# Softmax heads combined unscaled, sigmoid and silu in one piece each, and a new order of VectorE at the output projection, the seam and the router

## The edit

- The f and q projections of layer 0 are copied out of PSUM as they are. After all four f units one step (gates) takes sigmoid(-f) and sigmoid(f) over the whole of f, and after the last q unit and softmax head one step (silu) takes silu(q) in two pieces. VectorE's scaling of the gates (fk) follows at the q units.
- A softmax head is combined as p0 + p1 * (-lam * sum0 / sum1), without the division by sum0; the head norm that follows takes 1/sum0 into its root: the sums of squares are multiplied by its square, and the inverse root by it.
- The step "out" (TensorE's product) is split from "norm" (ScalarE, VectorE and GpSimd), and the first transposes of the output projection (oT) come ahead of the third and fourth product and norm.
- At the seam and the end, TensorE forms the last expert's rows (P) as steps of the list, in two pairs of banks, and the order of the additions changes.
- At the router VectorE takes the low part of the first gathered rows ahead of the weights, and the table of blocks (eid, slot) comes behind the low parts of the first gate piece.

The moved lines of the router are shortened in the diff.

```diff
@@ -142,14 +142,14 @@
                 stats, dT, fk = [], [], []
                 if n and before[2] in ("dq", "dk"):
                     stats, dT = [(k, *before[1:]) for k in ("sum", "stage")], [("dT", *before[1:])]
-                elif n and before[2] == "f":
-                    fk = [("fk", l, before[3])]
+                elif unit[2] == "q":
+                    fk = ([("gates", l)] if unit[3] == 0 else []) + [("fk", l, unit[3])]
                 if n < 6:
                     steps += stats + (halves[unit] if unit[3] == NT - 1 else [unit]) + dT
                 else:
                     steps += (stats[:1] + [halves[unit][0], da[2 * (n - 6)]] + stats[1:] + fk + [unit] + dT
                               + da[2 * n - 11:2 * n - 10])
-            steps.append(("cum", l))
+            steps += [("silu", l), ("cum", l)]
             fill = [h for u in units[20:] for h in halves[u]]
             weighted = [("gw", *u[1:]) for u in units[24:]]
             steps += levels[0] + levels[1]
@@ -160,7 +160,8 @@
             dS = [("dS", l, i) for i in range(NT - 1)]
             out = [("out", l, i) for i in range(NT)]
             steps += [fill.pop(0)] + last + [fill.pop(0), ("inter", l), fill.pop(0)] + weighted[0:2]
-            steps += [dS[0], dS[1], out[0], fill.pop(0), dS[2], out[1], fill.pop(0)] + weighted[2:4]
+            norm = [("norm", l, i) for i in range(NT)]
+            steps += [dS[0], dS[1], out[0], fill.pop(0), norm[0], dS[2], out[1], fill.pop(0), norm[1]] + weighted[2:4]
         else:
             steps += ([("alpha", l)] + units[4:6] + [("alpha2", l), units[6]] + halves[units[7]] + [units[8], ("fx", l)]
                       + units[9:11] + halves[units[11]] + [("cum", l)])
@@ -179,10 +180,10 @@
                 elif n == 10:
                     steps += [halves[unit][0], ("dS", l, 0), unit] + weighted(n - 1) + [("dS", l, 1)]
                 else:
-                    steps += [halves[unit][0], ("dS", l, 2), ("out", l, 0), unit] + weighted(n - 1) + [("out", l, 1)]
-            steps += weighted(len(rest) - 1)
-        out, oT, wo = ([(*k, i) for i in range(NT)] for k in (("out", l), ("oT", l), ("wo", l, 0)))
-        steps += [out[2], oT[0], out[3], oT[1], wo[0], oT[2], wo[1], oT[3], wo[2], wo[3]]
+                    steps += ([halves[unit][0], ("dS", l, 2), ("out", l, 0), unit] + weighted(n - 1)
+                              + [("norm", l, 0), ("out", l, 1)] + weighted(n) + [("norm", l, 1)])
+        out, norm, oT, wo = ([(*k, i) for i in range(NT)] for k in (("out", l), ("norm", l), ("oT", l), ("wo", l, 0)))
+        steps += [oT[0], out[2], oT[1], norm[2], out[3], norm[3], wo[0], oT[2], wo[1], oT[3], wo[2], wo[3]]
         n = 2 * l + 1
         hs, xTs, routes = ([(*k, i) for i in range(NT)] for k in (("h", n), ("xT", l), ("route", l)))
         wo = [("wo", l, 1, i) for i in range(NT)]
@@ -199,8 +200,8 @@
             return [stat[0], stat[1], h[0], h[1], hT[0], *own, halves[0], hT[1], stat[2], h[2], u[0], hT[2], stat[3],
                     h[3], u[1], hT[3], u[2], halves[3], u[3]]
         p = [("p", n, i) for i in range(NT)]
-        return [x[0], x[1], own[0], p[0], p[1], own[1], stat[0], h[0], own[2], own[3], x[2], hT[0], stat[1], halves[0],
-                h[1], p[2], x[3], hT[1], stat[2], u[0], p[3], h[2], hT[2], stat[3], u[1], h[3], hT[3], u[2],
+        return [x[0], x[1], p[0], own[0], p[1], own[1], stat[0], h[0], own[2], own[3], hT[0], stat[1], halves[0], h[1],
+                x[2], p[2], hT[1], stat[2], u[0], h[2], x[3], p[3], hT[2], stat[3], u[1], h[3], hT[3], u[2],
                 halves[3], u[3]]
 
     added, n = {}, NT
@@ -300,7 +301,8 @@
         mx = sb("score_max", [P, 2, 2])
         nb = sb("score_bias", [P, 2, 2])
         sm = sb("score_sum", [P, 2, 2])
-        rs = sb("score_rec", [P, 2, 2])
+        rs = sb("score_rec", [P, NT * NH, 2])
+        r0sq = sb("score_rec_sq", [P, NH])
         eid = sb("eid", [P, 16], I32)
         arena = cursor[0]
 
@@ -384,6 +386,7 @@
         g_hi_ready, g_lo_ready, piece_done = sem("group_high_ready"), sem("group_low_ready"), sem("piece_multiplied")
         hTh_ready, wa_ready = sem("hT_high_ready"), sem("w_a_parts_ready")
         rw_scaled = sem("router_scaled")
+        gates_ready, silu_ready = sem("gates_ready"), sem("queries_ready")
         zero_ready, zero_stored = sem("zero_rows_ready"), sem("zero_rows_stored")
         last_ready = sem("last_onehot_ready")
         w_half_loaded = sem("first_half_loaded")
@@ -501,7 +504,7 @@
                 bk.plan_loop((k, l), b, NE)
             bk.plan(("lastT", l), [7])
             for i in range(NT):
-                bk.plan(("P", l, i), ([0, 1], [4, 5], [2, 3], [4, 5])[i])
+                bk.plan(("P", l, i), ([2, 3], [4, 5])[i % 2])
 
         def bank(key):
             return PS[:, bk.uses[key][0], :]
@@ -781,7 +784,7 @@
                         power(xrs[:, s[2]:s[2] + 1])
                     elif s[0] == "sum":
                         power(dstd[:, s[3] % 2])
-                    elif s[0] == "out" or s[0] == "da" and s[2] >= 3 and (s[2] - 3) % NH == NH - 1:
+                    elif s[0] == "norm" or s[0] == "da" and s[2] >= 3 and (s[2] - 3) % NH == NH - 1:
                         power(rstd[:, 0:NH])
 
                 pool.wait_ge(idx_ready, l + 1)
@@ -925,10 +928,9 @@
                         else:
                             if what == "f":
                                 sc.wait_ge(zero_stored, 16 * NL)
-                                link(act_(C[:, u], z, ACT.Sigmoid))
-                                link(act_(K[:, u], z, ACT.Sigmoid, scale=-1.0))
+                                link(act_(C[:, u], z, ACT.Copy))
                             elif what == "q" and l == 0:
-                                link(act_(Q[:, u], z, ACT.Silu))
+                                link(act_(Q[:, u], z, ACT.Copy))
                             elif what in ("g", "g2"):
                                 c0 = GC if what == "g2" else 0
                                 link(act_(G[:, u, c0:c0 + GC], z, ACT.Silu))
@@ -941,6 +943,13 @@
                                 link(act_(dst[:, u], z, ACT.Copy, scale=scale))
                             sc.sem_inc(QKV_a, 1)
                             sc.sem_inc(bk.freed(s), 1)
+                    elif kind == "gates":
+                        act_(K[:], C[:], ACT.Sigmoid, scale=-1.0).then_inc(gates_ready, 1)
+                        sc.wait_ge(gates_ready, 1)
+                        act_(C[:], C[:], ACT.Sigmoid).then_inc(gates_ready, 1)
+                    elif kind == "silu":
+                        for p in range(2):
+                            act_(Q[:, 2 * p:2 * p + 2], Q[:, 2 * p:2 * p + 2], ACT.Silu).then_inc(silu_ready, 1)
                     elif kind == "dT":
                         what, u = s[2:]
                         bk.wait_full(sc, s)
@@ -956,8 +965,8 @@
                             link(act_(keT[:, i], bank(key), ACT.Copy))
                             sc.sem_inc(keT_ready, 1)
                             sc.sem_inc(bk.freed(key), 1)
-                    elif kind == "out":
-                        head_norm(s, DVS[l])
+                    elif kind == "norm":
+                        head_norm(("out", *s[1:]), DVS[l])
                     elif kind == "wo" and s[2] == 1:
                         i = s[3]
                         sc.wait_ge(x_new, x_count(l, "wo", i))
@@ -1095,6 +1104,19 @@
                 pe.matmul(out, ah, bl, start=False, stop=False)
                 return pe.matmul(out, al, bh, start=False, stop=final)
 
+            def rows_of_last(l, i):
+
+                key = ("P", l, i)
+                if i == 0:
+                    pe.wait_ge(bk.freed(("lastT", l)), bk.uses[("lastT", l)][1])
+                bk.acquire(pe, key)
+                for c in range(2):
+                    if i == 0:
+                        pe.wait_ge(y_ready, 2 * l + c + 1)
+                    ins = pe.matmul(PS[:, bk.uses[key][0] + c], lastT[:, i * P:(i + 1) * P],
+                                    y_last[0:CAP, c * GC:(c + 1) * GC], start=True, stop=True)
+                ins.then_inc(bk.filled(key), 1)
+
             for l in range(NL):
                 n_g = first_group[l]
                 n_wo = n_g + len(MIX[l])
@@ -1119,6 +1141,8 @@
                                 d = (4 * g + c) * P
                                 ins = pe.transpose(bank(k)[:, c * P:(c + 1) * P], src[:, i, d:d + P], ident[:])
                             ins.then_inc(bk.filled(k), 1)
+                    elif kind == "p":
+                        rows_of_last(l - 1, s[2])
                     elif kind == "alpha":
                         pe.wait_ge(hT_v, tr_no[("hT", 2 * l, NT - 1)])
                         pe.wait_ge(par2, 16 * 3)
@@ -1425,16 +1449,9 @@
                                                 start=k == 0, stop=k == DE // P - 1)
                         ins.then_inc(ov_pe[l], 1)
```

(126 more changed lines are left out.)

## The computation

```python
# even layer
log_f = log(lb + (1 - lb) * sigmoid(f));  key_in = (1 - lb) * sigmoid(-f)
o_hg  = chunk_gated_linear_attention(silu(q) * 128**-0.5, key_in, i, log_f)
o_a   = rms_norm(o_hg, hg_o_norm) * silu(g)
w     = softmax(mask(q1 k1^T / 8)) - lam * softmax(mask(q2 k2^T / 8))      # per head and block of 128 queries
o_b   = rms_norm(w @ v, subln) * (1 - lam_init)                            # per head, EPS = 1e-6
x    += concat(o_a, o_b) @ w_out
# every layer
h = rms_norm(x, ffn_norm)
weights, expert_id = top 2 experts of the token's best group, normalised, times the group's probability
x += sum over its experts of weight * ((silu(h @ w_gate[e]) * (h @ w_up[e])) @ w_down[e])
```

## Where the time went without the edit

| | |
|---|---|
| time, median of 3 runs | 1304.54 us (1303.98 to 1304.84) |
| the profiled execution, its span | 1303.31 us, 1301.5 us |
| TensorE matmul busy | 1171.5 us, 90% |
| VectorE busy | 916.6 us, 70% |
| ScalarE busy | 682.2 us, 52% |
| GpSimd busy | 95.5 us, 7% |
| chain that ended last | TensorE 60%, VectorE 22%, issue 10%, ScalarE 5% |
| mean granted TensorE clock | 0.955 of full speed |

### Its profile

The page is one execution under the profiler, slowest core; times in us unless marked ns, Lnnn a source line. Parts: engine busy times, 40 slices in busy tenths (PEclk is TensorE's granted clock), DMA queues, the critical chain, the costliest instruction groups (busy, mean ns, idle before and its releaser), DMA issues.

```text
span 1301.5 us, 16716 instructions
## 1 busy us (share of the span) xinstructions
PE 1171.5 (90%) x5676; PEld 886.2 (68%) x5676; DVE 916.6 (70%) x1247; ACT 682.2 (52%) x853; POOL 95.5 (7%) x132
## 2 busy tenths in 40 slices
PE   5998889979759999999987999998966999999995
PEld 4776578868636767666646678887854766676663
DVE  4656658564568888888976247646566888888886
ACT  4336751133327878777743251122323877878771
POOL 1120000010010000000030000001000000000003
PEclk9999999989869999999997999999977999999998
DMA  6231110131479999999960131113167999999955
GB/s 218 90 87 65 65 65 1 65 129 66 162 271 344 392 392 394 386 396 395 338 214 1 69 98 52 65 66 130 65 231 256 354 393 395 393 388 392 391 203 206
DMA packets 129644, 282.51 MB, mean 217 GB/s; under 512 B 18976, under 2 KB 19488, under 8 KB 129584
## 3 DMA queue, kind: packets, MB, share of 16 engines
q1 hardware_dynamic: 119680, 246.98, 51.4%
q0 software_dynamic: 6112, 21.76, 5.1%
q10 hardware_dynamic: 3792, 12.98, 2.6%
HBM read 262.83 MB, written 18.87 MB: 216 GB/s over the span
## 4 chain that ended last, share of the span: by engine, by line
PE 60%; DVE 22%; issue 10%; ACT 5%; POOL 1%; DVEq 1%; DMA 0%; ACTq 0%
PE PS L1094 18%; PE PS L1096 17%; PE PS L1095 17%; DVE expert_w_low L1836 6%; PE PS L1183 3%; PE PS L1120 2%; DVE group_low L1575 1%; ACT weight_high L861 1%; DVE G L1465 1%; DVE xgT_low L1844 1%; POOL rstd L765 1%; PE PS L1293 1%; DVE sum_sq L1461 1%; DVE act L1857 1%; DVE x_sb L1519 1%
## 5 line engine op out<-in xcount | busy, mean ns | idle before, releaser
L1836 DVE TENSOR_TENSOR expert_w_low<-expert_w,weight_high 128x1024 fp32r<-128x1024 f32 x368 | 426.3, 1220 | 73.2 <-ACT weight_high L861 70.8
L861 ACT ACTIVATE weight_high<-expert_w 128x1024 fp32r<-128x1024 f32 x384 | 374.9, 1048 | 64.6 <-PE PS L1096 56.3
L1094 PE MATMUL PS<-weight_high,xgT_high 128*96 128x512 f32 x512 | 205.7, 402 | 12.7 <-DVEq L1846 9.3
L1096 PE MATMUL PS<-weight_high,xgT_low 128*96 128x512 f32 x512 | 202.8, 396 | 0.0
L1095 PE MATMUL PS<-expert_w_low,xgT_high 128*96 128x512 f32 x512 | 202.4, 395 | 0.0
L1094 PE MATMUL PS<-group_high,hT_high 128*128 128x512 f32 x416 | 173.1, 416 | 11.6 <-DVEq L1562 4.5
L1095 PE MATMUL PS<-group_low,hT_high 128*128 128x512 f32 x416 | 166.7, 401 | 0.0
L1096 PE MATMUL PS<-group_high,hT_low 128*128 128x512 f32 x416 | 166.7, 401 | 0.0
L1094 PEld LDWEIGHTS PS<-weight_high,xgT_high 128*96 128x96 f32 x512 | 83.3, 163 | 47.4 <-DVEq L1846 9.9
L1094 PE MATMUL PS<-weight_high,actT_high 128*96 128x512 f32 x256 | 103.8, 405 | 9.1 <-DVEq L1871 8.5
L1575 DVE TENSOR_TENSOR group_low<-group_w,group_high 128x1024 fp32r<-128x1024 f32 x68 | 80.7, 1222 | 43.9 <-ACT group_high L885 41.2
(11 more groups left out here) (244 smaller groups left out, 1457.9 us busy)
## 6 DMA issues: line engine op xcount, KB each, us to landing
expert_w<-in_moe_w_gate SPq DMA_DIRECT2D x32, 2048.0 KB, 11.5
expert_w<-in_moe_w_up SPq DMA_DIRECT2D x32, 2048.0 KB, 10.4
expert_w<-in_moe_w_down SPq DMA_DIRECT2D x32, 2048.0 KB, 10.9
group_w<-in_even_w_in SPq DMA_DIRECT2D x6, 2048.0 KB, 7.8
group_w<-in_odd_w_in SPq DMA_DIRECT2D x6, 2048.0 KB, 7.9
y_rows<-yb ACTq DMA_DIRECT2D x30, 384.0 KB, 5.7
group_w<-in_even_w_out SPq DMA_DIRECT2D x2, 2048.0 KB, 7.7
h_rows<-h SPq DMA_DIRECT2D x8, 512.0 KB, 10.8
```

Source lines behind the costliest of these rows:

```text
L861: act_(hi, w, ACT.Copy).then_inc(w_hi, 1)
L1094: pe.matmul(out, ah, bh, start=first, stop=False)
L1096: return pe.matmul(out, al, bh, start=False, stop=final)
L1836: tt(lo, w, hi.bitcast(F32), ALU.subtract).then_inc(w_lo, 1)
```

## On the chip

The edit cost 0.57% of the run time.

The kernel became slower: 1310.45 us (median of five runs, 1309.26 to 1316.0) against 1304.54 us (1301.19 to 1305.86) beside it. The ratio estimated from all runs is 1.0057, with a 95% interval of 1.0040 to 1.0074 (the two medians alone give 1.0045).

A forecast was written before the change was run, and what follows sets the result against it. The prediction took TensorE as almost fully busy in the expert blocks, whose work stays, and summed 4 - 3.3 + 7 + 5 - 2 + 0.5 to about 11 us. It took 9.5 off and expected 1295 us, with 1287 to 1303.

The forecast's parts named there:

- I give 2 us back: Router: the table chain, now between the gate's low parts and the first activation, costs 2 us.
- The forecast's own way to slower: Heads and their end cost 8 us, late table makes VectorE lag 5 us a layer in expert blocks: 1309 us; slower 0.10.
- The router's gain: Router: shorter TensorE wait for the gathered rows' low part, 3 us back in layer 0 and 2 in layer 1.
- Softmax heads and silu: Layer 0 heads: 4 us gained; at their end 3.3 us lost, the silu delaying the recurrence.
- Output projection: Output projection, both layers: first low part ahead of the third head norm gains 3.5 us per layer, 7 us in both.
- The seam: Seam between the layers: the change brings half a microsecond.

## Afterwards

### Why the prediction was wrong

The forecast was 1295 us, with 1287 to 1303, from a sum of gains in the softmax heads, the output projection, the router and the seam, with 2 us given back for the block table's new place; measured were 1310.45 us.

**The main cause of the slowdown** is the place of the block table at the router. The change puts 8.8 us of small VectorE instructions between the low parts of the gate's weights and the product of gate and up that TensorE transposes next. TensorE waits 12.9 us for it in the two layers and runs at half clock (1.2 of 2.4 GHz) behind each wait, for 3.7 us in layer 0 and 5.8 us in layer 1, which costs 1.8 and 2.7 us more. That is 17.4 us, and 5.4 us less waiting for the first gathered rows stand against it: 12 us. With VectorE's old order at the router put back alone, the changed kernel took 1298.8 us instead of 1310.45; with that order changed alone, the kernel before took 1320.56 us instead of 1305.41; with only the table moved ahead of the second rows, into idle time, the changed kernel took 1295.34 us.

**The step that failed** is the term "I give 2 us back" for the table chain that now stands between the gate's low parts and the first activation. The place of the chain was seen, but its price was put at about a ninth: the wait alone is 12.9 us, and the half clock, which the forecast did not count, adds 4.5 us (the four transposes and twelve matmuls behind the wait took 4.9 us in layer 0, 398.11 to 402.99, and 5.8 us in layer 1, against 3.1 us before, 394.18 to 397.27 in layer 0). The length of the wait could have been read from rows of before. The table took VectorE from 364.9 to 373.7 us, 8.8 us. In the same trace the gate's low parts ended at 391.1 and the transposes of the product of gate and up began at 394.2, so 3.1 us of slack, 0.7 us of it for that product itself. Since the low parts and TensorE both come earlier once the rows go first, the slack stays (after: 388.4 and 391.7 us). A chain of 8.8 us and the product, 9.5 us, put into a slack of 3.1 us leave a wait of 6.4 us in each layer; measured were 6.45 and 6.49.

The forecast's own way to slower came to 1309 us, close to what was measured, and this is in part luck: it took 8 us from the sigmoids and silus, which cost nothing measurable, and 5 us a layer from the table as a lag inside the expert blocks, where the runs show one wait ahead of the first expert's transposes and nothing further behind it.

**The router's gain was sized rightly.** The wait for the low part of the first gathered rows fell from 9.3 to 3.9 us, 5.4 us where 5 were forecast. Between the kernel with VectorE's whole old order at the router (1298.8 us) and the one with the table in idle time (1295.34 us) 3.5 us of it arrive in the time.

**Softmax heads and silu.** Forecast were 4 us gained in the heads and 3.3 lost at their end. In the trace after, the last product of the heads comes 2.2 us earlier than before (3.3 us in the kernel with the router's old order put back, which is the same up to there, so 1.1 us is the spread of the traces), and the wait for the recurrence's first products rose from 2.9 to 5.6 us, 2.7 us. So both terms were near, and their sum is near nothing: with sigmoid and silu back at each unit the kernel took 1311.09 us against 1310.45, and TensorE comes to the transposes of the recurrence's keys, behind both terms, at 261.56 us against 261.76. The ten saved table loads come to 12.8 us of ScalarE, but ScalarE wasn't what TensorE waited for: its wait for the combined probabilities, VectorE's output, is 10.3 us before and 10.2 after, while ScalarE's own wait for VectorE's bias of the scores rose from 9.5 to 21.6 us (95 to 190 us). That wait of 10.2 us stood also with sigmoid and silu back, so the shorter combination shows no gain either. The Trainium skill's page "ScalarE: Activation LUTs" (section "What ACT_TABLE_LOAD costs") gives 1283 ns for a load, and the trace agrees (1283 ns); it adds a drain of about 1380 ns per switch, which does not appear here: the load ahead of the gathered sigmoids starts 0.17 us after the instruction before it, and the sigmoid follows it at once.

**Output projection.** Forecast were 7 us, 3.5 in each layer, for putting the first low part that TensorE waits for ahead of the third head norm. In layer 0 that part came: between the first transposes of the recurrence's keys (1.6 us later than before) and the second transposes of the projection (2.0 us earlier) 3.5 us are gained, as forecast, though 5.0 us of waiting stay ahead of the second transposes where 6.1 had been. But behind them now stands the fourth tile's product, which had been done before, so the first matmul of the projection starts at 289.70 us instead of 288.65, and by the third transposes 1.7 us of the gain are left. In layer 1 the wait in question had been only 0.8 of the 6.9 us that the forecast went by, so 3.5 us weren't there to gain: by the third transposes layer 1 gained 0.7 us (from 4.0 to 3.3 us later). The forecast counted the norm that left the front and not the product that came behind, and took layer 0's wait for both layers. Some 2.4 us of 7 arrived.

**The seam** gained 0.8 us (6.1 us late at the last expert's transposes, 5.3 at the first products of layer 1's decay), near the half microsecond forecast; in the traces of the other three kernels that have the new seam it is 0.6 to 2.9 us.

Without the table's new place the forecast's range would have held: 1298.8 and 1295.34 us lie within it. Not all of its terms would have: the output projection's was too large by over 4 us.

### What to carry to other kernels

When work is moved off one wait, look at which wait it is moved in front of: take its whole length, and set it against the slack of the next result that the busiest engine asks for. Idle time of the moving engine (here VectorE waiting for the second rows) is the place for it; moving one block of small instructions there was worth 15 us of 1310. A wait ahead of a stretch in which the busiest engine has almost no gaps stays in the total: here 5.8 us at the second expert were still 6.1 us at the fifteenth. And a wait read in one layer need not be there in the other: 6.1 and 0.8 us at the output projection.

### What the runs showed of the hardware

A wait of 6.45 us in the middle of dense matmuls costs more than itself: the granted clock was 0.51 from 395 to 400 us and 0.81 from 400 to 405, and the matmuls started 0.43 us apart instead of 0.23 until 401.8 us. In layer 1, behind 6.49 us, they did so for all of the twelve next matmuls, until 1019.5 us. Waits reported as ended by "issue" can still be waits for another engine: the two here, 12.9 us, ended 0.2 us behind VectorE's product of gate and up and went away when VectorE's order alone was changed.
